# All 256 tokens through the gate loop and the down product, instead of 224 tokens plus gathered rows for the last 32

### Which function is being tuned?

```python
s1, i1 = lax.top_k(s[:, :, 0], PEER_TOPK)
s2, i2 = lax.top_k(s[:, :, 1], PEER_TOPK)
...
e = (jnp.take_along_axis(i1, ci // PEER_TOPK, axis=-1) * N_KEYS
     + jnp.take_along_axis(i2, ci % PEER_TOPK, axis=-1))
g = jax.nn.softmax(sc, axis=-1)
u = expert_u[e]
act = jax.nn.gelu(jnp.einsum('td,thkd->thk', xb, u).astype(jnp.float32))
return jnp.einsum('thk,thkd->td', (g * act).astype(xb.dtype), expert_v[e])
```

### Which lines change?

The gates and the down product take all 256 tokens. The gate loop has 64 turns instead of 56; 66 columns are computed ahead of it instead of 74. A down chunk is three matmuls of 256 columns, its accumulators take four banks, and x is turned into the other four and copied. The stores of Gelu values, the indirect DMAs and the sums on VectorE are gone. Loops that were written out on ScalarE and VectorE are loops again. In the layers one weight split on ScalarE stands behind `mix_high` instead of ahead of it, and one stays ahead.

```diff
-TD = 224
-TS = T - TD
-U_AHEAD = 74
-BEFORE_PICKS = 45
-QUADS = TD // 4
+U_AHEAD = 66
+BEFORE_PICKS = U_AHEAD - 2 * SLOTS
+QUADS = T // 4
...
-        HP = sb("HP", [P, 2, 512], F32R)
+        Hh = sb("Hh", [P, 2, T], F32R)
+        Hl = sb("Hl", [P, 2, T], F32R)
...
-            pool.wait_ge(idx_in, 16 * GROUPS)
-            for g in range(GATHER_SLOTS):
-                gather(g)
-            pool.wait_ge(tail_out[0], 16 * 5)
-            pool.wait_ge(tail_out[1], 16 * 4)
-            for g in range(GATHERS):
-                pool.indirect_dma_start(ZD[:, g:g + 1], None, bass.AP(tail_h.tensor, 0, [[1, P * NK * TS], [1, 1]]),
-                                        bass.IndirectOffsetOnAxis(IDX[:, 1, g:g + 1], axis=0)).then_inc(zd_in, 16)
-            for g in range(GATHER_SLOTS, GATHERS):
-                gather(g)
...
-                    pe.matmul(DOWN[m][:, 0:2 * TD], ringh[:, slot, f], HP[:, part, 0:2 * TD], start=first, stop=False,
-                              skip_group_check=True)
-                    last = pe.matmul(DOWN[m][:, TD:HP_END], ringl[:, slot, f], HP[:, part, TD:HP_END], start=False, stop=final,
-                                     skip_group_check=True)
+                    last = product(A8[:, m, :], (ringh[:, slot, f], ringl[:, slot, f]), (Hh[:, part, :], Hl[:, part, :]),
+                                   first and m % 2 == 0, final and m % 2 == 1)
...
-                            pe.matmul(DOWN[c][:, TD + tb * P:TD + (tb + 1) * P], X[:, tb, c * P:(c + 1) * P], ident,
-                                      start=False, stop=False, skip_group_check=True)
-                if n == FOLD_AT:
-
-                    pe.wait_ge(gath_used, GATHERS)
-                    for c in range(KC):
-                        pe.matmul(DOWN[c][:, 2 * TD:HP_END], ACC[:, c * P:(c + 1) * P], SEL, start=False, stop=False,
-                                  skip_group_check=True)
+                            last = pe.transpose(W8[:, c, tb * P:(tb + 1) * P], X[:, tb, c * P:(c + 1) * P], ident)
+                    last.then_inc(xt_done, 1)
...
-                    if (U_AHEAD + j) % STAGE == 0:
-                        keep_tail((U_AHEAD + j) // STAGE - 1)
-                    tail_gelu(U_AHEAD + j, W4[:, UP_BANKS[j % 2], :])
...
+                split_high(U_LAYER + UNITS_PER_LAYER * layer + 37 + SLOTS)
+                mix_high(range(4, KC))
                 split_high(U_LAYER + UNITS_PER_LAYER * layer + 37 + SLOTS + 2)
-                mix_high(range(4, KC))
...
-                if added_after(n) is not None:
-                    add_gathered(added_after(n))
```

More of the change, by code:

```diff
@@ L34 @@
 UNIT = 1024
-TD = 224
-TS = T - TD
-HP_END = 2 * TD + TS
-U_AHEAD = 74
-BEFORE_PICKS = 45
-PICKS_MOVED = 55
-STAGE = 15
-QUADS = TD // 4
+U_AHEAD = 66
+BEFORE_PICKS = U_AHEAD - 2 * SLOTS
+QUADS = T // 4
 AMID = NK - U_AHEAD
@@ L110 @@
 TURN_AT = 6 * DOWN_TURNS + 2
-FOLD_AT = TURN_AT + 2
 FIRST_CHUNKS = [4, 5, 6, 7, 0, 1, 2, 3]
[L113 to L118, removed]
 G_OUT, G_QUERY, G_LAYER, G_PER_LAYER = 5, 7, 11, 12
@@ L181, in finished_before @@
 def finished_before(quad):
[L183 to L194, removed]
+    return max(0, quad - FIRST_AMID - 1)
 def units_through(g):
@@ L226, in home @@
                 sb(f"gap{nc.sbuf_base}", [P, n // 4])
-        flat = sb("H", [P, NK * T])
-        H = flat[:, 0:NK * TD].rearrange("p (a t) -> p a t", t=TD)
+        H = sb("H", [P, NK, T])
+        flat = H[:, :, :].rearrange("p a b -> p (a b)")
         n_const = sum(n for _, n in where.values())
@@ L306, in program @@
         GATED_HOT = halves[:, 2 * 4 * P:2 * 4 * P * (1 + GATE_PARTS)].rearrange("p (s n a e) -> p s n a e", s=2, n=4, a=GATE_PARTS)
-        at[0] = 60 * TD
+        at[0] = U_AHEAD * T
         QT = place(4096).rearrange("p (n t) -> p n t", n=2 * NH)
@@ L320, in program @@
         CWK = QT.rearrange("p n t -> p (n t)").rearrange("p (b h k) -> p b h k", b=NB, h=NH)
[L322 to L330, removed]
         at[0] = shared_end
@@ L359, in program @@
         A8 = A4[:, :, :].rearrange("p b (c t) -> p (b c) t", c=2)
-        DOWN = [W4[:, 0, :], W4[:, 1, :], W4[:, 2, :], W4[:, 3, :], A4[:, 2, :], A4[:, 3, :], A4[:, 0, :], A4[:, 1, :]]
         const_in = sem("const_in")
@@ L385, in program @@
         col_done = sem("col_done")
[L386 to L390, removed]
+        h_final, xt_done, xt_kept, v_done, v_back, end_gain = (sem(n) for n in (
+            "h_final", "xt_done", "xt_kept", "v_done", "v_back", "end_gain"))
         r1_ready, pair_done = sem("r1_ready"), sem("pair_done")
@@ L813, in down @@
             def down(slot, part, first=False, final=False):
-                for m in FIRST_CHUNKS if final else FIRST_COLUMN if first else range(KC):
+                for m in FIRST_CHUNKS if final else range(KC):
                     f = slice(m * P, (m + 1) * P)
-                    if first and m == UP_BANKS[(AMID - 1) % 2]:
+                    if first and m == 4:
                         pe.wait_ge(col_done, AMID)
-                    pe.matmul(DOWN[m][:, 0:2 * TD], ringh[:, slot, f], HP[:, part, 0:2 * TD], start=first, stop=False,
-                              skip_group_check=True)
-                    last = pe.matmul(DOWN[m][:, TD:HP_END], ringl[:, slot, f], HP[:, part, TD:HP_END], start=False, stop=final,
-                                     skip_group_check=True)
+                    last = product(A8[:, m, :], (ringh[:, slot, f], ringl[:, slot, f]), (Hh[:, part, :], Hl[:, part, :]),
+                                   first and m % 2 == 0, final and m % 2 == 1)
                     if final and m in FIRST_CHUNKS[1:-1:2]:
@@ L830, in ahead @@
                 up((U_PEER1 + s) % SLOTS, s)
-            turns = (U_AHEAD - SLOTS) // SLOTS
-            with pe.Fori(0, turns) as i:
+            with pe.Fori(0, U_AHEAD // SLOTS - 1) as i:
                 for s in range(SLOTS):
                     ahead(i, s)
-            for col in range(SLOTS * turns, U_AHEAD - SLOTS):
-                ahead(col // SLOTS, col % SLOTS)
             pe.wait_ge(pick_ready, NB)
@@ L843, in _ @@
             last.then_inc(pickT_done, 1)
[L844 to L847, removed]
+            for s in range(SLOTS):
+                ahead(U_AHEAD // SLOTS - 1, s)
             pe.wait_ge(pickT_ready, 1)
@@ L860, in _ @@
                     for a in range(GATE_PARTS):
-                        last = pe.matmul(W4[:, GATE_BANKS[q % 2], n * NK:(n + 1) * NK], FIRST_HOT[:, q % 2, n, :],
+                        last = pe.matmul(W4[:, q % 2, n * NK:(n + 1) * NK], FIRST_HOT[:, q % 2, n, :],
                                          GATED_HOT[:, q % 2, n, a, :], start=a == 0, stop=a == GATE_PARTS - 1)
@@ L865, in _ @@
                 if j is not None:
-                    if j == 1:
+                    if j == 0:
                         pe.wait_ge(u_gelu, SLOTS + U_AHEAD)
@@ L870, in _ @@
                         pe.wait_ge(amid_gelu, j - 1)
-                    up((U_AMID + j) % SLOTS, UP_BANKS[j % 2])
+                    up((U_AMID + j) % SLOTS, 2 + j % 2)
             pe.wait_ge(lo_done, U_DOWN + 1)
             pe.wait_ge(hl_done, 1)
+            pe.wait_ge(end_gain, 16)
+            pe.transpose(W4[:, 0, 0:KC], GF[:], ident[0:KC, 0:KC]).then_inc(end_turned, 1)
             down(U_DOWN % SLOTS, 0, first=True)
@@ L1223, in _ @@
             step(act.activation(primer[:, 0:1], zeros[:, 0:1], ACT.Gelu_apprx_tanh))
[L1225 to L1258, removed]
+            def ahead_high(i, s):
+                slot = (U_PEER1 + s) % SLOTS
+                act.wait_ge(slot_in[slot], 16 * i + 16 * ((U_PEER1 + s) // SLOTS + 2))
+                act.activation(ringh[:, slot, :], ring[:, slot, :], ACT.Copy).then_inc(hi_done, 1)
@@ new lines, in ahead_gelu, with ahead @@
+            def ahead_gelu(i, s):
+                act.activation(H[:, bass.ds(SLOTS * i + s, 1), :].rearrange("p a t -> p (a t)"), W4[:, s, 0:T],
+                               ACT.Gelu_apprx_tanh).then_inc(u_gelu, 1)
+            def ahead(i, s):
+                act.wait_ge(unit_used, SLOTS * i + (U_PEER1 + s + 1))
+                ahead_high(i, s)
+                ahead_gelu(i, s)
+            with act.Fori(0, BEFORE_PICKS // SLOTS) as i:
+                for s in range(SLOTS):
+                    ahead(i, s)
@@ L1262, in _ @@
                 act.activation(PICK[:, 2, tb, :], PICK[:, 2, tb, :], ACT.Exp).then_inc(gexp_done, 1)
[L1263 to L1267, removed]
-                    act.dma_start(IDX[q * TS:(q + 1) * TS, :, :], E[P - TS:P, :, q * GATHERS:(q + 1) * GATHERS]).then_inc(idx_in, 16)
-                    act.wait_ge(pick_ready, NB)
-                    act.dma_start(GQ[q * TS:(q + 1) * TS, :], PICK[P - TS:P, 2, 1, q * GATHERS:(q + 1) * GATHERS])\
-                        .then_inc(gq_in, 16)
+            for s in range(SLOTS):
+                ahead(BEFORE_PICKS // SLOTS, s)
             act.wait_ge(pickT_done, 1)
@@ L1274, in _ @@
                 .then_inc(pickT_ready, 1)
```

(107 more changed lines are left out.)

### What did one profiled run look like?

The page is one execution under the profiler, slowest core; times in us unless marked ns, Lnnn a source line. Parts: engine busy times, 40 slices in busy tenths (PEclk is TensorE's granted clock), DMA queues, the critical chain, the costliest instruction groups (busy, mean ns, idle before and its releaser), DMA issues.

```text
span 1246.5 us, 24587 instructions
## 1 busy us (share of the span) xinstructions
PE 1210.0 (97%) x8981; PEld 1140.3 (91%) x8981; DVE 746.7 (60%) x1485; ACT 703.3 (56%) x1370; POOL 727.5 (58%) x349
## 2 busy tenths in 40 slices
PE   7999999999999999998799999999999999899997
PEld 6888999999999999997799999999999989799895
DVE  3553069991007777883467777777756854547444
ACT  5585444445458777773355555555554655456554
POOL 7757868888886777777601111121038766577674
PEclk9999999999999999998899999999999999999999
DMA  6735545555554454456368778878665443354442
GB/s 243 262 106 195 180 141 190 189 194 194 189 193 164 155 173 164 154 168 233 116 206 273 272 268 270 279 269 272 225 222 179 144 135 135 128 203 155 132 156 101
DMA packets 67145, 237.69 MB, mean 191 GB/s; under 512 B 8912, under 2 KB 10360, under 8 KB 66688
## 3 DMA queue, kind: packets, MB, share of 16 engines
q1 hardware_dynamic: 57024, 206.14, 49.4%
q0 software_dynamic: 7392, 25.68, 6.0%
q10 hardware_dynamic: 2656, 4.90, 1.1%
HBM read 232.30 MB, written 6.31 MB: 191 GB/s over the span
## 4 chain that ended last, share of the span: by engine, by line
PE 89%; DVE 3%; ACT 3%; issue 2%; DMA 1%; POOL 1%; POOLq 0%; DVEq 0%; SPq 0%; ACTq 0%
PE W L575 29%; PE W L819 8%; PE A L819 8%; PE A L619 5%; PE A L626 5%; PE A L621 5%; PE A L821 4%; PE W L821 4%; PE A L599 3%; PE A L600 2%; PE A L604 2%; PE W L861 2%; POOL ringl L489 1%; PE A L752 1%; DMA ring<-exp_v 1%
## 5 line engine op out<-in xcount | busy, mean ns | idle before, releaser
L489 POOL TENSOR_TENSOR ringl<-ring,ringh 128x1024 fp32r<-128x1024 f32 x137 | 340.9, 2507 | 139.3 <-ACT ringh L1114 119.4
L519 POOL TENSOR_TENSOR ringl<-ring,ringh 128x1024 fp32r<-128x1024 f32 x126 | 302.1, 2397 | 90.0 <-ACT ringh L1310 47.6
L575 PE MATMUL W<-XTh,ringh 128*128 128x256 f32 x1024 | 292.5, 286 | 0.1
L575 PE MATMUL W<-XTl,ringh 128*128 128x256 f32 x1024 | 287.7, 281 | 0.0
L575 PE MATMUL W<-XTh,ringl 128*128 128x256 f32 x1024 | 287.7, 281 | 0.0
L1114 ACT ACTIVATE ringh<-ring 128x1024 fp32r<-128x1024 f32 x135 | 141.6, 1058 | 122.0 <-PE A L626 50.2
L1310 ACT ACTIVATE ringh<-ring 128x1024 fp32r<-128x1024 f32 x181 | 190.1, 1050 | 16.1 <-DMA ring<-exp_v 14.4
L575 PEld LDWEIGHTS W<-XTh,ringh 128*128 128x128 f32 x1024 | 194.9, 190 | 0.3 <-ACTq L1221 0.3
L575 PEld LDWEIGHTS W<-XTh,ringl 128*128 128x128 f32 x1024 | 193.8, 189 | 0.0
L575 PEld LDWEIGHTS W<-XTl,ringh 128*128 128x128 f32 x1024 | 192.4, 188 | 0.0
L1762 DVE TENSOR_TENSOR ringl<-ring,ringh 128x1024 fp32r<-128x1024 f32 x127 | 155.7, 1226 | 60.8 <-ACT ringh L1310 56.6
(11 more groups left out here) (298 smaller groups left out, 2240.7 us busy)
## 6 DMA issues: line engine op xcount, KB each, us to landing
ring<-exp_u SPq DMA_DIRECT2D x128, 512.0 KB
ring<-exp_v SPq DMA_DIRECT2D x128, 512.0 KB
ring<-w SPq DMA_DIRECT2D x72, 512.0 KB
ring<-w_out SPq DMA_DIRECT2D x24, 512.0 KB
ring<-w_in SPq DMA_DIRECT2D x20, 512.0 KB
ring<-w_query SPq DMA_DIRECT2D x16, 512.0 KB
skewed<-scratch POOLq DMA_DIRECT2D x1, 2048.0 KB, 11.1
H<-lng POOLq DMA_DIRECT2D x2, 1024.0 KB, 6.7
```

Source lines behind the costliest of these rows:

```text
L489: pool.tensor_tensor(ringl[:, slot, :], ring[:, slot, :], ringh[:, slot, :].bitcast(F32), ALU.subtract)\
L519: pool.tensor_tensor(ringl[:, slot, :], ring[:, slot, :], ringh[:, slot, :].bitcast(F32), ALU.subtract)\
L575: last = pe.matmul(dst, stationary[a], moving[b], start=start and n == 0, stop=stop and n == 2, skip_group_check=True)
```

### What were the times without the change?

| | |
|---|---|
| Median of 3 runs | 1249.51 us (1248.09 to 1252.05) |
| Profiled execution | 1248.27 us, span 1246.5 us |
| TensorE (PE) busy | 1210.0 us, 97% |
| VectorE, ScalarE, GpSimd busy | 746.7, 703.3, 727.5 us |
| Chain that ended last | PE 89%, DVE 3%, ACT 3%, issue 2%, DMA 1%, POOL 1% |
| Up product (L575) on the chain | 29% |
| Down product (L819, L821) on the chain | 8% + 8% + 4% + 4% |
| Software DMA queue | 7392 packets, 25.68 MB |

### What happened to the run time?

Run time went down by 0.6%.

The changed kernel took 1228.78 us (median of 42 runs), the kernel before 1248.24 us on the same chips: 19.5 us less, or 1.6%. The ratio is 0.994, with a 95% interval of 0.9919 to 0.9961; it leaves out runs more than 1.5% above the fastest of their kernel, which of before, whose runs spread from 1229.5 to 1265.9 us, is the slower half, and so it is nearer to 1 than the medians. Forecast were 1269 us, 1256 to 1284, and slower.

A forecast was written before the change was run, and what follows sets the result against it. TensorE was taken to bound both stages the change touches. 1249.5 + 38 (down columns) + 4 (gate loop) - 3.5 (folds) - 17 (start of down product) - 2 (end, layers) = 1269 us, range 1256 to 1284.

The forecast's parts named there:

- the price of a down column: Down product: 24 matmuls of 256 like an up column, 2.83 to 2.88 us instead of 2.56, 35 to 41 us more.
- The loss at the start of the down product: Idle TensorE, 2.8 and 9.2 us, plus about 10.7 us from the lower clock: 23 us, 10 to 20 expected back.
- the hand-over of the ring from up to down weights: Start of the down product, ring of three slots: it stays, so not all of the 23 us comes back.
- The gate loop, 4 us more for the eight columns that move into it: Eight columns move from the stage ahead (2.83 us) into the loop (period 3.35 us): 8 times 0.52, 4 us more.
- The 3.5 us for the folds that go away: Fold of x by matmuls (3.57 us) and of gathered rows (some 1.6) go, against 16 transposes: about 3.5 us less.
- the 2 us put down to an earlier split and a shorter end: Shorter end of the product and earlier split in the layers: may give 2 us.
- The prediction's own way to the other side, 1225 us: Down matmuls lack the up columns' overhead, 2.56 us a column, whole 23 us back: about 1225 us; faster 0.05.

The follow-up runs named there:

- the second execution of before: The kernel before run once more with no edit: measured 1240.42 us, span 1238.4 us.

### Why was the prediction wrong?

- **The main cause of the measured outcome: the 32 indirect fetches of single values are gone, and issued in a row they cost some 20 us.** With them alone taken out of the kernel before, it took 1216.1 us instead of 1253.0, and two traces whose matmuls follow each other at the same pace differ by 19.3 us in their spans. Put back into the changed kernel, in a row, they brought it from 1228.8 to 1277.6 us (in the trace, some 31 us of this lie at the start of the down product and some 13 us in a slower pace of the matmuls); spread over 64 columns of the down product, it took 1231.5 us. While GpSimd issued them, from 570 to 616 us in the trace of before, TensorE was idle for 11.4 of 55 us and its granted clock was 0.81. The idle time lay between columns: ScalarE made the high part of H for the next column 3.4 to 7.1 us after the matmul that it waits for had ended, against 0.2 us in the trace of after. With the fetches put back, matmuls within a column were late too, mostly 0.7 to 1.4 us apart instead of 0.11. That the row of fetches causes this is shown, how it does is not.
- **The step that failed most: the price of a down column, 2.83 to 2.88 us, taken from one trace as if it were fixed.** The prediction read it from the up columns of the kernel before and added 35 to 41 us for 128 down columns. That a down column of the same matmuls costs what an up column costs was right: in the trace of after both took 2.72 us. But so 128 columns cost 20 us more than at 2.56 us, not 38. The price itself occurs: with plain four-byte DMAs in the changed kernel, the down columns of one execution took 2.83 us.
- **The loss at the start of the down product was about right at 23 us; that only 10 to 20 us of it come back was not.** The prediction kept a part of this stall for the hand-over of the ring from up to down weights. In the trace of after the down matmuls run from 551.5 us on without a wait: all of it, some 22 us, came back. In the kernel before without the single-value fetches the stall was gone, although the hand-over and the gathers of whole rows stayed.
- **Why that price moved.** A matmul with 256 columns starts every 113 ns or every 118 ns, at a granted clock of 1.00, and the program alone does not decide which. The unchanged kernel had 2.83 us per column in one execution and 2.72 us in another, 8 us faster in all. The changed kernel with plain four-byte DMAs in it had both in one execution, 2.72 us ahead of the gates and 2.88 us in the gate loop (where 2.79 is the other), and took 1249.5 instead of 1227 us. The first trace of before stood at the slow pace through the whole up product, that of after at the fast one: 128 columns times 0.10 us, 13 us of the difference between the two spans, are this and not the change. What sets the pace is not shown here, nor whether a program can make one of the two likelier; of the changed kernel's 42 runs, 32 lay within 6 us of its fastest.
- **The gate loop, 4 us more for the eight columns that move into it, was right:** at the fast pace it took 379.5 us from the first up to the first down matmul in the kernel before (167.9 to 547.4), 383.4 us after (168.1 to 551.5).
- **The 3.5 us for the folds that go away stand:** the transposes of x show as 1.75 us after, the folds of x and of the gathered rows as 3.57 and some 1.6 us before. **The layers:** 323.1 us after against 328.0 and 330.7 us in two executions of before. Variants of the changed kernel took 323.5 to 328.1 us, those of before 327.3 and 329.2 us; so the 2 us put down to an earlier split and a shorter end were of the right order, but no run isolates them.
- **The prediction's own way to the other side, 1225 us, came close by luck.** It had the whole stall come back, which it did, but a down column at 2.56 us. At 2.72 us the columns cost 20 us more than that; the pace of the up product (13 us) and shorter layers (5 us), which it did not have, made up for them.

The sum again, with what was measured, from the first trace of before to that of after: 20 for the columns, 4 for the gate loop, minus 3.5 for the folds, minus 22 for the stall, minus 13 for the pace of the up product, minus 5 in the layers and minus 1.5 ahead of the up product are minus 21, and the spans differ by 21.2 us. Against the second execution of before (1238.4 us), whose up product ran at the pace of after, the change is worth 13 us. The fastest runs of the two kernels, 1229.5 and 1226.2 us, differ by only 3.3 us; no trace of these two is at hand, so what the row of fetches cost in that run of before is not known.

The narrower down product of before was no mistake: without indirect DMAs, and with the last 32 tokens' down product left out, the kernel took 1211.6 us, 17 us less than the changed one's 1228.8 us. Its gain of some 20 us was spent by fetching the values in a row.

### What carries over to other kernels?

Before a stall is put down to a hand-over, look at what each queue was issuing between its first and its last microsecond; here the stall lay within the time in which an engine off the path issued 32 small DMAs, and the one run without them settled it. A run of indirect DMAs issued back to back beside a dense matmul stage should be spread over it, one per few columns, which stayed within 3 us of no fetches here. When a price is read from one trace and multiplied by a thousand matmuls, see first how much it varies between stages and executions: 4 ns per matmul were 13 us per 3,072.

### What did the runs show of the hardware?

- A back-to-back stream of float32r matmuls (128x128 weights, 256 columns, new weights each time) has two steady paces, 113 and 118 ns, at the same granted clock of 1.00. Either holds for hundreds of microseconds and can change between stages of one execution. Pairs of 448 and 256 columns took 320 ns where the up columns of the same execution ran at the fast pace and where they ran at the slow one. The Trainium skill, on the page "TensorE: Matmul & The Clock Gate", section "Back-to-back issue gap", gives N/2.4 plus 2.5 ns for an isolated matmul, by which 109 ns is an estimate for 256 columns, and says that in a stream of weight loads and matmuls both set the spacing. The traces are 4 and 9 ns above that estimate.
- While GpSimd issued 32 indirect DMAs in a row (0.94 us each, 0.3 us apart), steps of other engines came late: ScalarE started 3.4 to 7.1 us after the matmul that it waits for had ended (0.2 us otherwise), and in one column of the run with the fetches put back, TensorE's matmuls, which wait for nothing there, came mostly 0.7 to 1.4 us apart. 32 plain ones in a row (16.9 us for all) did not do this, nor did indirect ones 5.4 us apart. Through which path they meet is not shown.
